# Scoring a pair of attention heads together, and storing x by token tiles, in a decoder layer on eight cores

### What is the reference?

```python
h = rms_norm(x, g_mix)
qa, ka, va, ra, ga_low, qb, kb, vb = split(h @ w_in)
oa = rms_norm(gla_chunked(qa, ka, va, log_a), g_gla_out) * silu(ra)
ob = dilated_mixture(rope(qb), rope(kb), vb)     # scores = q k^T / 8, softmax, @ v, three windows
x = x + concat(oa, ob) @ w_out
x = x + peer(rms_norm(x, g_peer), w_peer_q, sub_keys, u_table, v_table)
x = x + (p @ w_ple_proj) * sigmoid(rms_norm(x, g_ple) @ w_ple_gate)
out = rms_norm(x, g_final)
```

### Which lines change?

There are three parts. First, the two heads of a pair are scored in one go: four products, of which two use the lower 64 partitions and two the upper, in banks 3 to 5 of PSUM; the output of a head's product with v moves from bank 3 to the upper half of bank 7. Second, `big` is ordered by token tile, then by k, so that a tile with both its parts is one piece of 8 KB in each partition; a weight chunk that lands in a tile is one such piece. Raw x now lands in other buffers (`x1`, `hT`, the places of keys and gates), and the load of the core's own x waits until the first of these is free. Third, the load of chunk 4 of the expert queries is issued ahead of that of the sub-keys.

```diff
+        x_stage = [x1[:], *(s["hT_raw"][:, i * SEQ:(i + 1) * SEQ] for i in range(2)),
+                   *(k_place[:, i * SEQ:(i + 1) * SEQ] for i in range(3)),
+                   *(gk_place[0][:, i * SEQ:(i + 1) * SEQ] for i in range(2))]
+
+        def x_part(k, tokens, part):
+
+            return big[:, tokens.start // P:tokens.stop // P, part * KD + k, :]
...
+        def score_place(h):
+
+            return ps[:, 3:6, :].rearrange("p b c -> p (b c)")[:, (h % 2) * KEYTOK:(h % 2 + 1) * KEYTOK]
...
             for i, (k, tokens) in enumerate(X_PIECES):
-                sp.dma_start(big_raw[:, KD + k, tokens], a["xT"][:, k, tokens]).then_inc(half_in if i == 0 else x_in[k], 16)
+                sp.dma_start(x_stage[k][:, tokens], a["xT"][:, k, tokens]).then_inc(half_in if i == 0 else x_in[k], 16)
...
+            sp.wait_ge(m["x_lo"], 2)
             sp.dma_start(x1[:], a["x_own"]).then_inc(m["const_in"], 16)
...
+            W.load(sp, C_WQ + 4)
             sp.wait_ge(*W.left["T", OWN])
             sp.dma_start(keys, a["keysT"]).then_inc(x_in[3], 16)
-            for n in range(C_WQ + 4, C_GATE + 1):
+            for n in range(C_WQ + 5, C_GATE + 1):
                 W.load(sp, n)
...
-                raw = big_raw[:, KD + k, tokens]
-                A(big[:, k, tokens], raw, ACT.Copy, scale=gT[:, k:k + 1]).then_inc(m["x_hi"], 1)
+                raw = x_stage[k][:, tokens]
+                A(x_part(k, tokens, 0), columns(raw), ACT.Copy, scale=gT[:, k:k + 1]).then_inc(m["x_hi"], 1)
...
             def maximum(h):
-                dve.wait_ge(m["scored"], h + 1)
+                dve.wait_ge(m["scored"], 2 * (h // 2) + 2)
...
-                    out=probs[h % 2], in0=ps[:, 4:6, :].rearrange("p b c -> p (b c)")[:, 0:KEYTOK], in1=bias,
+                    out=probs[h % 2], in0=score_place(h), in1=bias,
...
-                TS(cat[:, GW + h * AD:GW + (h + 1) * AD], ps[:, 3, 0:AD],
+                TS(cat[:, GW + h * AD:GW + (h + 1) * AD], ps[:, 7, CW:CW + AD],
...
-                        last = mm(columns(out), xh[b][:, k, t * P:(t + 1) * P], W.row(n, c, k),
+                        last = mm(columns(out), xh[b][:, t, k, :], W.row(n, c, k),
...
-                        last = mm(out, W.part(n, b)[:, 2 * k + half, :], xh[c][:, k, tokens],
+                        last = mm(columns(out), W.part(n, b)[:, 2 * k + half, :], xh[c][:, tokens.start // P:tokens.stop // P, k, :],
...
-            def score(h):
-                if h:
-                    pe.wait_ge(m["topped"], h)
+            def score(i):
+                if i:
+                    pe.wait_ge(m["topped"], 2 * i)
...
-                i, rows = h // 2, slice((h % 2) * AD, (h % 2 + 1) * AD)
-                mm(ps[:, 4, :], qT[rows, i, :], kT[rows, i, 0:BANK], start=True, stop=True)
-                mm(ps[:, 5, 0:KEYTOK - BANK], qT[rows, i, :], kT[rows, i, BANK:KEYTOK], start=True, stop=True)\
+                low, high = (slice(j * AD, (j + 1) * AD) for j in range(2))
+                half = KEYTOK - BANK
+                mm(ps[:, 3, :], qT[low, i, :], kT[low, i, 0:BANK], start=True, stop=True)
+                mm(ps[:, 4, half:BANK], qT[high, i, :], kT[high, i, 0:half], start=True, stop=True)\
+                    .then_inc(m["high_begun"], 1)
+                mm(ps[:, 5, :], qT[high, i, :], kT[high, i, half:KEYTOK], start=True, stop=True).then_inc(m["scored"], 1)
+                pe.wait_ge(m["high_begun"], i + 1)
+                mm(ps[:, 4, 0:half], qT[low, i, :], kT[low, i, BANK:KEYTOK], start=True, stop=True)\
                     .then_inc(m["scored"], 1)
...
             def turn(h):
                 pe.wait_ge(m["exped"], h + 1)
                 if h:
                     pe.wait_ge(m["pT_ready"], h)
+                    pe.wait_ge(m["mixed_read"], h)
...
-                    if h < AH:
-                        score(h)
+                    if h < AH and h % 2 == 0:
+                        score(h // 2)
...
-        big_raw, big = (t.rearrange("p (k t) -> p k t", t=SEQ) for t in raw_and_rounded(nc, top, "big", 2 * KD * SEQ))
+        big_raw, big = (t.rearrange("p (t k c) -> p t k c", t=NT, c=P) for t in raw_and_rounded(nc, top, "big", 2 * KD * SEQ))
...
-        rings["T"] = tuple([t[:, :, i * P:(i + 1) * P] for i in range(NT)] for t in (big_raw, big))
+        rings["T"] = tuple([t[:, i] for i in range(NT)] for t in (big_raw, big))
```

More of the change, by code:

```diff
@@ L261, in mix_stage @@
 def mix_stage(nc, sem, W, s, a):
-    big, big_raw, ident, x1, ps, xg, hT, norm = (s[n] for n in ("big", "big_raw", "ident", "x1", "ps", "xg", "hT", "norm"))
+    big, ident, x1, ps, xg, hT, norm = (s[n] for n in ("big", "ident", "x1", "ps", "xg", "hT", "norm"))
     keys = s["keys"]
@@ L360, in mix_stage @@
                  "cum_ready dq_ready qexp kexp qd_ready kd_ready sufexp kend_ready unit_done unit_copied intra_done "
-                 "attn_zero attn_ready opened kx_done kx_hi kx_lo xb_hi xb_lo kend_hi kend_lo state_done state_ready scored topped exped "
+                 "attn_zero attn_ready opened kx_done kx_hi kx_lo xb_hi xb_lo kend_hi kend_lo state_done state_ready high_begun scored topped exped "
                  "pT_done pT_ready mixed mixed_read o_done o_summed o_ready cat_done catT_hi "
@@ L703, in vector @@
                     wait_x(dve, i)
-                    raw = big_raw[:, KD, tokens]
+                    raw = x_stage[k][:, tokens]
                     steps(TT(sq_sum[:, tokens], raw, raw, ALU.mult))
@@ L708, in vector @@
                 dve.wait_ge(m["x_hi"], i + 1)
-                V.scalar_tensor_tensor(out=big[:, KD + k, tokens], in0=big_raw[:, KD + k, tokens],
-                                       scalar=gT[:, k:k + 1], in1=big[:, k, tokens].bitcast(F32),
+                V.scalar_tensor_tensor(out=x_part(k, tokens, 1), in0=columns(x_stage[k][:, tokens]),
+                                       scalar=gT[:, k:k + 1], in1=x_part(k, tokens, 0).bitcast(F32),
                                        op0=ALU.mult, op1=ALU.subtract).then_inc(m["x_lo"], 1)
@@ L953, in tensor @@
             mm = nc.tensor.matmul
-            xh = (big[:, 0:KD, :], big[:, KD:2 * KD, :])
+            xh = (big[:, :, 0:KD, :], big[:, :, KD:2 * KD, :])
             def natural(n, t, out):
@@ L987, in tensor @@
                     for b, c in PASSES:
-                        last = mm(ps[:, t, 0:FIRST_W], xh[b][:, k, t * P:(t + 1) * P], W.row(C_GK, c, k),
+                        last = mm(ps[:, t, 0:FIRST_W], xh[b][:, t, k, :], W.row(C_GK, c, k),
                                   start=(k == 0 and (b, c) == PASSES[0]),
@@ L1149, in mix @@
                 for t in range(KT_TILES):
-                    last = mm(ps[:, 3, 0:AD], probsT[h % 2][:, t, :], v_att[:, t, h * AD:(h + 1) * AD],
+                    last = mm(ps[:, 7, CW:CW + AD], probsT[h % 2][:, t, :], v_att[:, t, h * AD:(h + 1) * AD],
                               start=(t == 0), stop=(t == KT_TILES - 1))
@@ L1776, in layer @@
         W = Weights(nc, sem, rings, src)
-        shared = {"big": big, "big_raw": big_raw, "ident": ident, "x1": x1, "xg": xg, "ps": ps[:], "norm": norm,
+        shared = {"big": big, "ident": ident, "x1": x1, "xg": xg, "ps": ps[:], "norm": norm,
                   "hT_raw": hT_raw, "hT": [hT[:, i * D:(i + 1) * D].rearrange("p (k t) -> p k t", k=KD) for i in range(2)],
```

### Where does the old version spend its time?

How to read it: one execution, slowest core, us unless ns; L and a number is a source line. 1 busy time by engine, 2 the same in 40 slices (tenths; PEclk the granted TensorE clock), 3 DMA queues, 4 the chain that set the end, 5 groups by cost and what they waited for, 6 DMA issues and landing times.

```text
span 663.3 us, 7140 instructions; the slowest of 8 cores (657.0 to 663.3 us)
## 1 busy us (share of the span) xinstructions
PE 521.6 (79%) x2440; PEld 341.5 (51%) x2440; DVE 404.5 (61%) x902; ACT 295.5 (45%) x641; POOL 195.6 (29%) x154
## 2 busy tenths in 40 slices
PE   6999999999999938767767777777667765966574
PEld 6988989899898814323323323323323321422244
DVE  4954587735343497558658558558548567634377
ACT  5731736533256533443443543443542544523354
POOL 0000212140027634334224334334424334432200
PEclk9999999999999969998998987998998989899998
DMA  8853132520298999999999999999999999999972
GB/s 236 291 164 125 61 127 104 165 90 1 80 308 290 312 301 321 339 345 339 340 336 331 340 345 331 332 330 345 325 345 330 338 334 337 339 330 343 335 292 73
DMA packets 33604, 178.21 MB, mean 269 GB/s; under 512 B 3872, under 2 KB 10656, under 8 KB 13472
## 3 DMA queue, kind: packets, MB, share of 16 engines
q0 software_dynamic: 18432, 134.23, 59.6%
q1 hardware_dynamic: 14992, 43.40, 20.2%
q10 hardware_dynamic: 144, 0.14, 0.1%
HBM read 176.83 MB, written 0.52 MB: 267 GB/s over the span
## 4 chain that ended last, share of the span: by engine, by line
DMA 39%; PE 37%; DVE 12%; ACT 7%; issue 2%; SPq 2%; POOL 0%; DVEq 0%; POOLq 0%; ACTq 0%
DMA x_rows<-in_experts,x_expert 32%; PE ps L1683 10%; PE ps L960 7%; PE ps L969 5%; DVE x_rows L1574 5%; DMA w_L_raw<-in_w_chunks 4%; PE ps L1162 3%; DMA big_raw<-in_w_chunks 2%; PE ps L1150 2%; PE ps L1257 2%; DMA m_late_raw<-in_w_chunks 1%; SPq L423 1%; PE ps L1128 1%; ACT x_diag L1417 1%; DVE big L195 1%
## 5 line engine op out<-in xcount | busy, mean ns | idle before, releaser
L1683 PE MATMUL ps<-x_rows,x_diag 128*128 128x512 f32 x508 | 264.1, 649 | 102.4 <-ACT x_diag L1417 102.0
L1574 DVE CUSTOM_DVE_ANT_0 x_rows<-x_rows,xg 128x1024 f32<-128x1024 f32 x128 | 156.1, 1225 | 138.8 <-DMA x_rows<-in_experts,x_expert 138.4
L1376 POOL DMA_INDIRECT x_rows<-in_experts,x_expert x128 | 145.7, 1138 | 250.8 <-PE ps L1683 241.4
L1683 PEld LDWEIGHTS ps<-x_rows,x_diag 128*128 128x128 f32 x508 | 93.5, 202 | 228.3 <-ACT x_diag L1417 153.8
L1408 ACT ACTIVATE x_acts<-x_dots,s_norm 128x1 f32<-128x1 f32 x128 | 37.6, 294 | 213.9 <-DVE x_dots L1574 213.0
L960 PE MATMUL ps<-w_H,big 128*128 128x256 f32 x320 | 61.1, 286 | 0.0
L1417 ACT ACTIVATE x_diag<-s_ident,x_weight 128x128 f32<-128x128 f32 x127 | 51.0, 401 | 4.1
L1655 PE MATMUL ps<-big,hT 128*128 128x256 f32 x152 | 51.5, 422 | 0.2 <-issue 0.2
L960 PEld LDWEIGHTS ps<-w_H,big 128*128 128x128 f32 x320 | 50.8, 191 | 0.7 <-issue 0.6
L960 PE MATMUL ps<-w_L,big 128*128 128x256 f32 x160 | 45.2, 283 | 0.0
L1411 ACT ACTIVATE x_weight<-x_gate,x_acts 128x1 f32<-128x1 f32 x128 | 37.7, 295 | 4.2
(11 more groups left out here) (299 smaller groups left out, 814.0 us busy)
## 6 DMA issues: line engine op xcount, KB each, us to landing
w_L_raw<-in_w_chunks SPq DMA_DIRECT2D x13, 1024.0 KB, 6.2
big_raw<-in_w_chunks SPq DMA_DIRECT2D x8, 1024.0 KB, 10.5
big_raw<-in_xT SPq DMA_DIRECT2D x7, 512.0 KB, 11.8
big_raw<-in_x_before SPq DMA_DIRECT2D x6, 512.0 KB, 4.2
w_H_raw<-in_w_chunks SPq DMA_DIRECT2D x3, 1024.0 KB, 9.2
m_late_raw<-in_w_chunks SPq DMA_DIRECT2D x2, 1024.0 KB, 9.8
x_rows<-in_experts,x_expert POOLq DMA_INDIRECT x128
m_k_raw<-in_w_chunks SPq DMA_DIRECT2D x1, 1024.0 KB, 9.9
```

What stands on the lines that cost most here:

```text
L1376: nc.gpsimd.indirect_dma_start(rows[i % RING][:], None, a["experts"], bass.IndirectOffsetOnAxis(ap=expert[:, i:i + 1], axis=0))\
L1574: V.tensor_tensor_reduce(out=u, in0=u, in1=xg[:], scale=1.0, scalar=0.0, op0=ALU.mult, op1=ALU.add, accum_out=dots[:, i:i + 1]).then_inc(m ...
L1683: last = mm(ps[:, 4 + half, :], diag[i % DIAG][:], rows[i % RING][:, D + half * BANK:D + (half + 1) * BANK], start=(i == 0), stop=(i == LA ...
```

### How long did it take before?

| | |
|---|---|
| time, median of 3 runs | 670.76 us (669.56 to 670.86) |
| the profiled execution | 665.06 us, span 663.3 us on its slowest core |
| TensorE (PE) busy | 521.6 us, 79% |
| VectorE (DVE) busy | 404.5 us, 61% |
| ScalarE (ACT) busy | 295.5 us, 45% |
| GpSimd (POOL) busy | 195.6 us, 29% |
| DMA, mean over the span | 269 GB/s, 178.21 MB |
| chain that ended last | DMA 39%, PE 37%, DVE 12%, ACT 7% |

### Did it help?

Change in run time: -0.68%.

The changed kernel was faster than the kernel before on the same chip: the ratio of the times is 0.9932, with a 95% interval from 0.9918 to 0.9947, where the kernel before had a median of 670.64 us. That is 4.6 us less (670.64 x 0.0068), or 666.1 us.

A forecast was written before the change was run, and what follows sets the result against it. It took TensorE first, then the DMA queue, to bound the kernel where the change acts. Its sum was 670.8 - 4.4 (earlier freed tiles) - 2.0 (larger pieces) = 664.4 us; it predicted 664.5 us, range 660 to 669.

The forecast's parts named there:

- both terms of the sum: 670.8 - 4.4 - 2.0 us: tiles of x freed earlier by overlapped scores, and faster loads in 8 KB pieces.
- the two heads' scores overlap in TensorE: Attention stage: each head uses 64 of 128 rows, so scores on alternating array halves overlap; 1.4 to 1.5 us less per pair.
- A pair at 1.5 us, 1.45 us less each: Attention scoring: a pair costing 2.96 us was estimated at 1.5 us when its heads use alternating array halves.
- Six heads before the tiles come free, 4.4 us earlier: Six heads are scored before the last product freeing the tiles of x; loads there begin 3 x 1.45 = 4.4 us earlier.
- The fourth pair falls into idle time and adds nothing: Before the late-space chunk lands, TensorE was taken as idle, so the fourth pair's gain would add nothing.
- Landing in 8 KB pieces makes the queue faster, 2.0 us: Chunks into tiles, 176 to 206 us: 8 KB pieces instead of sixteen of 512 B raise the DMA rate, counted as 2 us.
- The swap of chunk 4 and the sub-keys is worth nothing: Weight queue: asking for chunk 4 ahead of the sub-keys swaps two 1 MB loads with slack, worth nothing.
- An earlier start of the gathers is an earlier end: Gathers keep the DMA engines full, so starting them earlier ends the kernel earlier; no separate size.
- The rival, slower by strided reads of x without overlap, 673.5 us: Row halves do not overlap and products reading x in four runs lose a tenth: about 673.5 us; slower given 0.07.

### Why was the prediction right, and where its sizes were off?

The prediction was 664.5 us, 6.3 us less than before, with a range of 660 to 669; measured were 4.6 us less (ratio 0.9932, interval 0.9918 to 0.9947). Direction and main mechanism held; one step on the way was read wrongly, and both terms of the sum were too large. Some of the runs below were made on a chip on which the kernel before took 665.7 us, so they are told by their ratio to it.

**The main cause is that the two heads' scores overlap in TensorE.** With the four products of a pair in series, and all else changed, the kernel took as long as before (ratio 1.0000, 0.9983 to 1.0017), against 0.9932 and 0.9937 for the changed kernel on other occasions. With the paired scoring as the only change it took 0.9961 of the time before (0.9947 to 0.9976), 2.6 us less: about half of the whole. The other half needs x stored by tiles, and in the traces the two parts help each other, as told below.

**A pair at 1.5 us, 1.45 us less each.** This term was mis-sized. A pair takes 1.83 us instead of 2.96, so 1.13 us less. The lower head's last 256 columns start 0.65 us after the upper head's 512 and still take 0.33 us when those have ended; without this tail a pair would take 1.50 us. The row from which the overlap was taken had it too: eight products of 256 columns on four row groups took 1.08 us, where one alone takes 0.43 us, so a perfect overlap would have been 8 x 0.43 / 4 = 0.86 us. The same share lost on a pair gives 1.48 x 1.08 / 0.86 = 1.86 us, an estimate from these rows that comes close to what was measured.

**Six heads before the tiles come free, 4.4 us earlier.** The stretch from the first score to the last product of x by the decayed keys (kx), which frees the tiles of x, fell from 53.3 to 50.0 us on every core, by 3.3 us. Three pairs save 3.4 us; three products with v that no longer follow a score save 0.2 us each; a new stall of 0.5 us, where a 4.51 us split of a weight chunk on VectorE now holds up TensorE, takes about as much back. The first score itself started 0.9 us later in the trace after the change, and 0.2 to 0.5 us later in the kernels with x by tiles than with the paired scoring alone, all on one chip. The prediction had no term for this; whether the change causes it is not shown.

**The fourth pair falls into idle time and adds nothing.** This step was wrong. Before the output projection the chain of waits showed 8.77 us of DMA, the load of a weight chunk, and the prediction read it as TensorE idle; but TensorE was busy for 19.18 of the 20 us from 200 to 220 us, and idle for 0.82 us before the projection. Its own work and the chunk's landing ended nearly together, and the projection began 33.2 to 33.4 us after the last kx product on every core. After the change five cores need 31.9 us there and gain 1.3 us, as much as a pair (1.13 us) and a product with v (0.2 us) save; on the other three the chunk now comes last, and they need 33.1 to 34.4 us. The mean gain is 0.7 us.

**Landing in 8 KB pieces makes the queue faster, 2.0 us.** The faster queue came. From the first load into a freed tile to the landing of the chunk that the projection can wait for it took 29.8 us on average over the cores before, and as much with the paired scoring alone. With x by tiles it took 28.9 us in the changed kernel, 28.4 us with heads scored singly and 28.0 us with paired scoring and the sub-keys loaded ahead of chunk 4 again: 0.9 to 1.8 us less. From 2.5 to 10 us after the first load a core moved 304 to 307 GB/s with pieces of 512 B and 354 to 368 with pieces of 8 KB, with the DMA engines busy throughout in both. The loads are also issued faster, two in 0.80 us instead of 2.82.

What it is worth was not reasoned rightly, as an earlier landing is an earlier projection only where TensorE is done with its own work. With x by tiles and heads scored singly the chunk landed 1.4 us earlier, and the projection began 33.2 us after the last kx product as before. With the paired scoring alone TensorE would be ready after 31.9 us, but the chunk kept the projection until 32.9 us; with x by tiles as well (and the sub-keys first) it was 32.0 us. So x by tiles is worth 0.9 us here, by letting the fourth pair's saving through, and nothing without the paired scoring. The measured times say more than that: 1.5 us with heads scored singly (ratio 0.9977, 0.9963 to 0.9992), where the mean of the cores gained 0.3 us and the slowest core 1.4 us, and 2.9 us on top of the paired scoring (0.9918, 0.9900 to 0.9937, against 0.9961). That this is near the predicted 2 us is in part luck; what makes up the rest, and why the slowest cores gain most, is open.

**The swap of chunk 4 and the sub-keys is worth nothing.** In time no difference was measured: on one chip the ratios were 0.9937 with the swap and 0.9932 without it, each to 0.2%. In the traces it costs a little: the projection began 32.8 us after the last kx product with the swap and 32.3 us without it.

**An earlier start of the gathers is an earlier end.** This held on the mean of the cores: with the paired scoring alone the first gather came 3.6 us earlier, and the mean span was 3.9 us shorter. It held less for the time, which is that of the slowest core: 3.0 us, since the slower core of each neighbouring two fell from 5.6 to 6.6 us behind. The prediction had counted on every core gaining alike.

**The rival, slower by strided reads of x without overlap, 673.5 us.** Neither half came: the products that read x in four runs took 339 ns each and 31.8 us in all, as before, and the halves overlapped. Its sum was not quite right either: a tenth of 31.8 us on top of 670.8 is 674.0 us.

### What carries over to other kernels?

Where a product uses half of the rows, order the pieces so that neighbours lie in different halves, and price the pair from its pieces, with the tail of the last one, not as half. Before a wait for a DMA in the chain is called idle time, look at how busy the waiting engine was in that stretch, and on more than one core: where two things end together, speeding up one of them gives little, and both together can give more than their sum. Compare loads and landings over all cores, as the core of the page is the slowest and need not be typical. Compare traces only from the same chip, and for a time that is the slowest core's, look at the spread of the cores beside their mean.

### What was not expected of the hardware?

- The same kernel took 665.7 us on one chip and 671.05 us on another. In the changed kernel with the sub-keys first, whose trace was taken on both, the stretch from first to last gather was 387.6 and 391.2 us, while the stretch to the last kx product was 50.0 us on both.
- Neighbouring cores do not end alike. On chip A the slower of two ended on average 5.6 us behind the other before the change, 6.6 us with the paired scoring, and 4.4 us with the other two parts alone, though which of the two is the slower changes from run to run.
- With the DMA engines busy throughout, weight chunks moved at 304 to 307 GB/s a core where most land in pieces of 512 B and at 354 to 368 GB/s where they land in pieces of 8 KB (means of 8 cores, from 2.5 to 10 us after the first load). The gain is uneven: over the first 20 us core 0 of the changed kernel moved 319 GB/s and core 1, its neighbour, 281, where core 0 moved 281 before.
- The issuing engine is also taken for longer with the small pieces: two loads of 1 MB took 2.82 us to issue with pieces of 512 B and 0.80 us with pieces of 8 KB.
